# First value strip of the gated mixer by seven block products, with the gate's work placed one step later

## The diff under test

The stage `gla_v` now uses seven products for both strips. The fourth weight sum of the first strip comes by an accumulating DMA on GpSimd's queue. On ScalarE the gate's logarithm moves from the lead of the first value strip to behind the rounding of its fifth operand, the exponentials of the chunk form to its end, and those of the state into the second value strip. On VectorE the gate sum and the first scans stand before the eighth operand's remainder, the other scans before the tenth's, and the state gates in the second strip.

```diff
-            stage("gla_v", (False, True))
+            stage("gla_v", (True, True))
@@ GpSimd
                     sum_f4("gla_qk", 1, odd_w_in)
+                    sum_f4("gla_v", 0, odd_w_in, 2 * GH * GK)
                     sum_f4("gla_v", 1, odd_w_in, 2 * GH * GK)
@@ ScalarE
                     take_k = transposed("gla_qk", qk, v_strips[0], late, scale=rst, pre="pre_mix1", at_lead=gate_rank,
-                                        before_8=root_row, before_9=rank_hi, at_end=gate_parts,
-                                        behind_left=gate_logs)
+                                        before_8=root_row, before_9=rank_hi, at_end=gate_parts)
...
-                    natural(v_strips[0], gv, 0, v_strips[1], take_k, exp_state, scale=rst, before_7=exp_chunks)
-                    natural(v_strips[1], gv, 2 * NB, r_strips[0], at_end=exp_query, scale=rst)
+                    natural(v_strips[0], gv, 0, v_strips[1], lambda: (take_k(), gate_logs()), at_end=exp_chunks, scale=rst)
+                    natural(v_strips[1], gv, 2 * NB, r_strips[0], before_9=exp_state, at_end=exp_query, scale=rst)
@@ VectorE
                     v0 = v_strips[0]
-                    gate_sum()
-                    rest8(v0, lambda: (take_k(), scans(range(4))), take_m1(v0, 0, gv[:, 1, 0:NB], rst),
-                          lambda: (scans(range(4, 8)), centred()))
-                    state_gates()
                     v1, (r0, r1) = v_strips[1], r_strips
-                    lead(v1, nothing, take_m1(v0, 1, gv[:, 1, NB:2 * NB], rst))
-                    rest11(v1, nothing, chunk_forms, state_keys)
+                    rest11(v0, take_k, lambda: (gate_sum(), scans(range(4))), lambda: (scans(range(4, 8)), centred()))
+                    lead(v1, nothing, lambda: right_banks(v0, (gv[:, 0, NB:2 * NB], gv[:, 1, NB:2 * NB]), rst))
+                    rest11(v1, state_gates, chunk_forms, state_keys)
@@ TensorE
                     v0, v1 = plan["gla_v"]["strips"]
-                    quad(v0, 0, rest)
-                    quad(v0, 1)
+                    strip11(v0, "gla_qk", after_0=rest)
                     strip11(v1, "gla_qk")
```

## What the kernel has to compute

```python
def odd_mixer(h, w_in, gate_w, gate_b, gnorm, w_out):
    proj = h @ w_in                                   # (256, 2048) @ (2048, 6160)
    K, V = GLA_KEY_DIM, GLA_VAL_DIM                   # 1024, 2048
    q, k, v, r, a = jnp.split(proj, [K, 2 * K, 2 * K + V, 2 * K + 2 * V], axis=-1)
    g = jax.nn.log_sigmoid((a @ gate_w + gate_b).astype(F32)) / GLA_GATE_NORMALIZER
    o = gla_chunked(q, k, v, g)                       # per head
    o = rmsnorm(o, gnorm) * jax.nn.silu(r)
    return o.reshape(B, S, V).astype(h.dtype) @ w_out

# in gla_chunked, chunks of L = 64 tokens:
    b = jnp.cumsum(chunks(g), axis=3)
    b_ref = b[:, :, :, L // 2:L // 2 + 1]
    b_last = b[:, :, :, L - 1:]
    qi = q * jnp.exp(b - b_ref)
    ki = k * jnp.exp(b_ref - b)
    q_inter = q * jnp.exp(b)
    k_state = k * jnp.exp(b_last - b)
    decay = jnp.exp(b_last[..., 0, :])
```

## Baseline

| What | Value |
|---|---|
| Median of 3 runs | 2816.52 us (2816.49 to 2817.05) |
| Profiled execution, own time | 2816.44 us |
| Profiled execution, span | 2814.7 us |
| PE busy | 2801.9 us (100%) |
| DVE busy | 2389.3 us (85%) |
| ACT busy | 1691.6 us (60%) |
| POOL busy | 62.5 us (2%) |
| Mean granted clock of TensorE | 0.999 |

### Profiler output for the unedited kernel

How to read it: one execution, slowest core, us unless ns; L and a number is a source line. 1 busy time by engine, 2 the same in 40 slices (tenths; PEclk the granted TensorE clock), 3 DMA queues, 4 the chain that set the end, 5 groups by cost and what they waited for, 6 DMA issues and landing times. The chain is left out here.

```text
span 2814.7 us, 31976 instructions
## 1 busy us (share of the span) xinstructions
PE 2801.9 (100%) x12900; PEld 2328.8 (83%) x12900; DVE 2389.3 (85%) x1572; ACT 1691.6 (60%) x1469; POOL 62.5 (2%) x117
## 2 busy tenths in 40 slices
PE   9999999999999999999999999999999999999998
PEld 8888888888888888888888888788888888888887
DVE  7988787799599888989888778799599889889987
ACT  6666555556366656657565675556456556656654
POOL 0000000000000000000000000000000000000000
PEclk9999999999999999999999999999999999999999
DMA  7674755656556456456648656766555565465654
GB/s 271 237 282 166 274 196 189 239 209 241 188 214 223 177 198 239 171 188 225 224 180 287 211 165 228 254 204 233 206 213 203 182 239 202 170 227 203 231 195 149
DMA packets 277330, 600.37 MB, mean 213 GB/s; under 512 B 9104, under 2 KB 9136, under 8 KB 271808
## 3 DMA queue, kind: packets, MB, share of 16 engines
q1 hardware_dynamic: 267968, 532.72, 53.1%
q0 software_dynamic: 8336, 55.12, 5.7%
q10 hardware_dynamic: 880, 10.49, 1.0%
HBM read 577.32 MB, written 20.97 MB: 213 GB/s over the span
## 5 line engine op out<-in xcount | busy, mean ns | idle before, releaser
L1365 DVE TENSOR_TENSOR w_lo<-wide,w_hi 128x2048 fp32r<-128x2048 f32 x576 | 1303.3, 2286 | 253.4 <-ACT w_hi L695 250.6
L695 ACT ACTIVATE w_hi<-wide 128x2048 fp32r<-128x2048 f32 x576 | 1097.5, 1916 | 481.0 <-PE ps L2232 349.7
L2232 PE MATMUL ps<-w_hi,act_hi 128*128 128x512 f32 x3076 | 818.5, 390 | 0.8 <-ACT w_hi L714 0.7
L2232 PE MATMUL ps<-w_lo,act_hi 128*128 128x512 f32 x3072 | 813.8, 389 | 0.9 <-DVE w_lo L1365 0.9
L2232 PE MATMUL ps<-w_hi,act_lo 128*128 128x512 f32 x3072 | 813.1, 389 | 0.0
L2232 PEld LDWEIGHTS ps<-w_lo,act_hi 128*128 128x128 f32 x3072 | 576.3, 188 | 121.7 <-DVE w_lo L1365 2.2
L2232 PEld LDWEIGHTS ps<-w_hi,act_lo 128*128 128x128 f32 x3072 | 576.5, 188 | 120.0
L2232 PEld LDWEIGHTS ps<-w_hi,act_hi 128*128 128x128 f32 x3076 | 574.9, 188 | 120.2 <-issue 2.7
L1369 DVE TENSOR_TENSOR wide<-wide,wide 128x2048 f32<-128x2048 f32 x134 | 306.7, 2289 | 5.9
L695 ACT ACTIVATE w_hi<-w_sum 128x2048 fp32r<-128x2048 f32 x48 | 92.2, 1921 | 116.3 <-DVE w_sum L1369 98.0
L1369 DVE TENSOR_TENSOR w_sum<-wide,wide 128x2048 f32<-128x2048 f32 x48 | 109.8, 2289 | 35.4 <-PE ps L2232 35.4
(11 more groups left out here) (314 smaller groups left out, 1898.3 us busy)
## 6 DMA issues: line engine op xcount, KB each, us to landing
wide<-in_ffn_w_gate SPq DMA_DIRECT2D x88, 1024.0 KB, 8.0
wide<-in_ffn_w_up SPq DMA_DIRECT2D x88, 1024.0 KB, 7.4
wide<-in_ffn_w_down SPq DMA_DIRECT2D x88, 1024.0 KB, 7.1
wide<-in_odd_w_in SPq DMA_DIRECT2D x48, 1024.0 KB, 5.7
wide<-in_xattn_wv SPq DMA_DIRECT2D x32, 1024.0 KB, 7.2
wide<-in_even_w_in SPq DMA_DIRECT2D x32, 1024.0 KB, 7.1
wide<-in_xattn_wq SPq DMA_DIRECT2D x32, 1024.0 KB, 5.6
wide<-in_xattn_wo SPq DMA_DIRECT2D x32, 1024.0 KB, 6.4
```

The lines of the kernel that those rows point to most:

```text
L695: nc.scalar.activation(w_hi[:, c % W_SLOTS, :], src, ACT.Copy).then_inc(hi_done, 2)
L1365: nc.vector.tensor_tensor(w_lo[:, c % W_SLOTS, :], src, w_hi[:, c % W_SLOTS, :].bitcast(F32), ALU.subtract).then_inc(lo_done, 2)
L2232: return nc.tensor.matmul(dst, lhs, rhs, start=start, stop=stop, skip_group_check=loose)
```

## Measured

| What | Before | After |
|---|---|---|
| Median | 2816.57 us (6 runs, 2816.17 to 2817.05) | 2825.99 us (6 runs, 2824.18 to 2830.41) |
| Span of the profiled execution | 2814.7 us | 2824.0 us |
| Its own time | 2816.44 us | 2825.75 us |
| PE / DVE / ACT busy | 2801.9 / 2389.3 / 1691.6 us | 2803.8 / 2402.9 / 1699.8 us |

What follows compares the result with a forecast made beforehand. TensorE was taken to bound the kernel. Waits of 3.5, 1.6 and 4 us less 2.7 us for the saved product, with small waits, made about 7 us slower: 2823.3 us, range 2817.5 to 2827.5.

Steps and rivals of the forecast that it cites:

- one product in eight: Value strips on TensorE: seven products in place of eight gain 2.7 us, if TensorE stays fed.
- the logarithm's 6.3 us: ScalarE's queue before product 5's snapshot, first strip: TensorE waits 3.5 us, VectorE idles for 4.5 us.
- product 8 of the first strip: Gate sum and four scans on VectorE hold its remainder until about 1657.5, 1.6 us late.
- 84 us of work against 83: Both value strips: with the extra work they ask some 84 us of VectorE while TensorE needs 83.
- 82 + 13 = 95 us: The 13 us: VectorE's added work, three more subtractions and three sums of 2.2 us each.
- the last operand: Second value strip: VectorE starts behind, carries the state gates, gives product 8's operand at about 1703, 4 us late.
- 3.5 + 1.6 + 4 - 2.7: Wait at product 5, lateness at product 8 of first and second strips, less the saved product: about 7 us slower.
- the second and third terms: VectorE's lateness with product 8's operand: 1.6 us in the first strip, 4 us in the second.
- The strongest way to the other side: VectorE's 16 us of waiting before 1630 carry both strips, snapshots come in time, only the product counts: 2813.8 us.
- The early sums: VectorE's added sums, made sooner, fill old slack lying early, 7.1 us ahead of 1629.81; afterwards nothing to catch up with.

## Looking back

### Why the prediction was right, and where its sum was off

The main cause of the slower time: VectorE's queue comes late to one operand, the remainder for product 8 of the second value strip. TensorE begins the last third of that product's first half at 1703.2 us in place of 1695.7, in spite of the product saved ahead of it. Those 7.5 us, and 1.7 us that TensorE loses behind the wait because its clock has fallen to the lower level, are 9.2 of the 9.3 us between the two profiled spans. Two things make VectorE late, and leaving each out showed its share: without the logarithm on ScalarE, which together with 0.75 us of waiting for the added DMA holds VectorE idle for 5.1 us, the kernel took 2819.95 us, 6.0 less; without VectorE's own gate sum and scans (7.2 us) it took 2821.89 us, 4.1 less, of which 1.7 us is the slow stretch that did not follow in the profiled run; without both 2815.50 us, 10.5 less than the 2825.99 us of the change. A third is the place of the state gates, an elementwise step of 2.2 us that the change moved into the second strip: with both left out TensorE still waits 1.25 us for VectorE there. That these gates make it is worked out from the queues and wasn't run.

The profiled runs line up by that one moment. The slow clock is what the twelve matmuls behind it took over 2.7 us, and the last columns are set against the kernel before (1695.74, span 2814.7 us). The table is a sum and no proof by itself: behind the last wait all kernels do the same work, so that its end and the pace behind it must give the span.

| Kernel | First strip begins | Last wait ends | Later by | Slow clock behind it | Sum | Span longer by |
|---|---|---|---|---|---|---|
| After | 1630.23 | 1703.23 | 7.5 | 1.7 | 9.2 | 9.3 |
| First wait filled with idle matmuls | 1630.39 | 1703.66 | 7.9 | 0 | 7.9 | 8.2 |
| Last wait filled with idle matmuls | 1630.35 | 1703.35 | 7.6 | 0 | 7.6 | 7.8 |
| Logarithm moved back | 1630.30 | 1701.55 | 5.8 | 0 | 5.8 | 6.0 |
| Gate sum and scans left out | 1631.18 | 1701.28 | 5.5 | 0 | 5.5 | 5.7 |
| Logarithm left out | 1630.33 | 1697.43 | 1.7 | 1.7 | 3.4 | 3.5 |
| Both left out | 1630.77 | 1694.86 | -0.9 | 0 | -0.9 | -0.7 |

Before, the first strip begins at 1630.32 us. Two of the profiled runs begin it 0.5 and 0.9 us later, a delay that their traces have by 19 us from the start, where no edit reaches; counted from the strip's start, leaving out the gate sum and scans brings the last wait's end 2.9 us forward, and not 2.0.

The prediction, 2823.3 us in a range of 2817.5 to 2827.5, held the 2825.99 us, and its direction was right. Point by point:

- That one product in eight of the strip is worth 2.7 us, and that TensorE has no waits to hide anything in: right. Twelve matmuls take 2.72 us in every run at the full clock.
- That the logarithm's 6.3 us stand before a snapshot and make TensorE wait 3.5 us, and VectorE 4.5 us: right in place, 4.0 and 5.1 us measured. The sum had no term for the added DMA, which held ScalarE for 0.75 us ahead of the logarithm; that is about the difference. The Trainium skill, "ScalarE: Activation LUTs", section "Table sets: the hidden batching unit", lists a set of tables that holds both the exponential and the logarithm, with which one load would do; this case's trace doesn't show that saving, as each of the two is preceded by a load of 1.28 us, 2.6 of the 6.3 us.
- That product 8 of the first strip would wait 1.6 us: not seen after (the strip was already 2.9 us late from the slow clock), but exactly seen once idle matmuls had kept the clock up, 1.58 us.
- That VectorE would be as full as TensorE, 84 us of work against 83: right in substance, 55.0 of the 57.3 us up to the last wait. The two windows of the kernel before cover 99 us and give 82 + 13 = 95 us against 96; the 84 stands on no row.
- That VectorE would deliver the last operand at about 1703 us: right, the wait ends at 1703.23. This is what carried the forecast. The single terms of the sum (3.5 + 1.6 + 4 - 2.7, which is 6.4 and was told as about 7) did not come out as they stand. Measured were waits of 4.0, 0 and 2.0 us and a small one of 0.8, and the 2.9 us that TensorE lost at the lower clock behind the first wait took up most of what the second and third terms were to hold. The total agrees all the same because VectorE, which had almost no idle time after the logarithm, reaches this operand at the same time whether TensorE waited or was slow before it; the moment gives 7.5. Where VectorE has time to spare this doesn't hold: with its gate sum and scans left out it stood waiting for TensorE's bank between the strips, and the first wait of 4.1 us and its slow stretch counted in full.
- The term that was missing is the clock behind the last wait. The sum took TensorE to go on at full pace, and in the profiled run twelve matmuls cost 1.7 us more. That accounts for most of the 2.7 us between the forecast and the median. It is probably not there in every run: the lowest runs of the change, and of both kernels with idle matmuls, lie at 2824.0 to 2824.2 us, close to the 2824.1 us that 2816.6 and 7.5 give; of the change itself, no run but the profiled one has a trace to show it.
- The strongest way to the other side, 2813.8 us with VectorE's early idle time carrying it through: wrong. The early sums were indeed made sooner, yet the idle time came back behind the logarithm, and even with the logarithm, the gate sum and the scans left out the time was 2815.5 us, as the second strip with the state gates in it leaves TensorE waiting 1.25 us for VectorE.

### What to carry to other kernels

When one engine is never idle and others feed it in strict order, walk the feeders' queues forward and look for the last operand that comes late: as long as that feeder has no idle time of its own on the way, the time follows that moment, not the sum of the waits ahead of it. A repair that only fills an earlier wait or removes a slow stretch then brings nothing, as the filled first wait showed (2.9 us of slow clock gone, and the last wait ended no sooner), while one that lets the feeder start sooner does (4.4 us for the logarithm moved back). Trading matmuls for elementwise sums paid nothing here because the feeding engine had no slack after the point where it was last idle; idle time that lies ahead of that point can't be spent later. By the same reading, a long step of another purpose belongs where nothing behind it in its queue is waited for within its own length, and that is to be checked against snapshots and bank copies as well as against operands; both places tried here failed this (waits of 4.0 and 2.5 us), and no run shows one that passes.

### What the runs showed of the hardware

Behind a wait of 2 to 4 us TensorE's clock can be at its lower level, 1.2 GHz, but the same wait doesn't always bring it there. The waits of over 1 us in the two value strips, over the traces of all kernels:

| Wait | Cases | Slow stretch behind it |
|---|---|---|
| 4.0 to 4.1 us | 3 | in all three; 2.9, 1.7 and 1.7 us lost |
| 2.5 us | 1 | yes; 1.6 us lost |
| 2.0 to 2.1 us | 4 | in two, 1.7 us lost each time; none in the other two |
| 1.2 to 1.7 us | 7 | in none |

After 4.0 us the granted clock of the next 6.5 us was 0.55 with the change; with the same wait of 3.96 us in the kernel with the last wait filled, it was 0.75 over 6.7 us. By the Trainium skill, "TensorE: Matmul & The Clock Gate", section "What's actually happening", the array runs at half its clock until recent activity releases it, and the monitor that decides doesn't start over with the kernel, so that the same code meets it at different phases. The traces agree in the two levels (0.43 and 0.227 us for a matmul of 512 columns). That equal waits had unequal outcomes fits the phases, but no run here shows them.

The kernel with the change also spreads more (2824.18 to 2830.41 us) than the one before (2816.17 to 2817.05 in the same comparison, but up to 2819.76 in 31 runs of a later one). The clock can be part of it, and so can the kernel's first 19 us, which differ by up to 0.9 us between the traces; which of them makes the spread is not shown. Even at a granted clock of 1.00 the first four matmuls behind a wait took 1.03 us to the next row in place of 0.91.

The DMA that adds the fourth weight sum of the first strip landed 9.1 us after its issue, where a plain load of the same 1024 KB in the same stretch took 5.3 us in the median.
